# First projections of a two-block network: shift and scale by column blocks, three projection tiles on each feature

## The edit

The modulation weights are loaded by blocks of 128 shift and 128 scale columns (AWC) instead of by rows. Blocks 0 to 3 are multiplied and summed by TensorE alone (16 matmuls of one column), blocks 4 to 7 by eight small VectorE steps and two matmuls. Each feature is scaled as its block is ready. Three projection tiles run on each feature, the third with places and PSUM banks of its own. x is turned with three PSUM pairs in rotation, and copied by VectorE (six) and ScalarE (two). The issue of the tables on the DMA queue waits in addition for the third tile's last matmul, and the latent sums come after the V tile. The second pack of small vectors (PACKB) is loaded and turned later.

```diff
+    def bank_of(t):
+        return 4 if t == 2 else 2 * (t % 2)
...
+    def pe_three_tiles(high, low, made, before):
+
+        ts = range(3)
+        for k in range(DT - 1):
+            before(k)
+            pe.wait_ge(*made(k))
+            for t in ts:
+                pe_feature(t, k, high, low)
+        before(DT - 1)
+        pe.wait_ge(*made(DT - 1))
+        for t in (1, 0, 2):
+            pe_feature(t, DT - 1, high, low)
...
+    def sp_mod_columns(f):
+        if f < 4:
+            sp.wait_ge(*awk_loaded[f].at("x", f))
+        else:
+            sp.wait_ge(*ack_summed.at(f - 4))
+        for part in range(2):
+            src = d["ada_w"][0, :, part * DM + f * P:part * DM + (f + 1) * P].rearrange("(k p) n -> p k n", p=P)
+            sp.dma_start(AWC[:, f % 4, :, rows(part)], src).then_inc(*awk_loaded[f % 4].landed(f, part))
...
+        sp.wait_ge(*packs_clear.at("a"))
+        sp_pack(0)
+        for t in range(3):
+            sp_weights(t)
+            sp_mod_columns(t)
+        sp_mod_columns(3)
+        sp.wait_ge(*packs_clear.at("b"))
+        sp_pack(1)
+        for f in range(4, DT):
+            sp_mod_columns(f)
...
+    def pe_mod_columns(f):
+
+        if f >= 2:
+            pe.wait_ge(*mod_made.at(0, "sum", f - 2))
+        if f >= BY_PE:
+            pe.wait_ge(*awk_used.at(f, DT - 1))
+            for part in range(2):
+                last = pe.matmul(ps[:, 6 + f % 2, 2 * f + part:2 * f + part + 1], ACK[:, f % 2, rows(part)], ONEC[:, 0:1], start=True,
+                                 stop=True)
+        else:
+            if f == 0:
+                pe.wait_ge(*cs_made.at())
+                pe.wait_ge(*rcs_made.at())
+            pe.wait_ge(*awk_loaded[f % 4].at(f, 1))
+            for part in range(2):
+                for k in range(DT):
+                    last = pe.matmul(ps[:, 6 + f % 2, 2 * f + part:2 * f + part + 1], AWC[:, f % 4, k, rows(part)], CS[:, k:k + 1],
+                                     start=(k == 0), stop=(k == DT - 1))
+        last.then_inc(*ack_summed.up(f))
...
+        for f in range(DT):
+            pe.wait_ge(*x_copied(f))
+        pe_mod_columns(0)
+        pe_stay_awake(10, 0)
+        pe_mod_columns(1)
+        pe_stay_awake(10, 0)
...
+    def dve_scaled(f):
+
+        m = slice(f, f + DT + 1, DT)
+        dve.wait_ge(*ack_summed.at(f))
+        dve.tensor_tensor(MOD[:, m], ps[:, 6 + f % 2, 2 * f:2 * f + 2], col["ada_b"][:, m], ALU.add).then_inc(*mod_made.up(0, "sum", f))
+        dve.wait_ge(*mod_made.at(0, "sum", f))
+        dve.scalar_tensor_tensor(GS[:, 0, f:f + 1], MOD[:, DT + f:DT + f + 1], 1.0, col["norm_w"][:, f:f + 1], ALU.add,
+                                 ALU.mult).then_inc(*mod_made.up(0, "gain", f))
...
+        dve.scalar_tensor_tensor(T1[:, f % 2, :], X[:, f, :], GS[:, 0, f:f + 1], RCS[:, :], ALU.mult, ALU.mult).then_inc(
+            *n_scaled.up(0, f))
...
     def dve_modulate():
...
         dve_scaled(0)
...
         dve_scaled(1)
...
+        dve_lower(0)
+        for f in range(2, DT):
+            dve_scaled(f)
+            dve_lower(f - 1)
+            if f + 2 in range(BY_PE, DT):
+                dve_mod_sum(f + 2)
+        dve_lower(DT - 1)
...
     def act_modulate():
...
         for f in range(DT):
...
+            act.wait_ge(*n_scaled.at(0, f))
+            act.activation(HH[:, f, :], T1[:, f % 2, :], ACT.Identity, bias=MOD[:, f:f + 1]).then_inc(*n_high.up(0, f))
+            if f < 2:
+                act_high(f + 1)
...
     def sp_even_proj():
-        sp_weights(EVEN_PROJ[0])
-        sp_weights(EVEN_PROJ[1])
-        sp_weights(EVEN_PROJ[2])
-        sp.wait_ge(*x_copied.at(DT - 1))
+        for f in range(DT):
+            sp.wait_ge(*x_copied(f))
         sp.dma_start(d["spill"], X[:, :, :]).then_inc(*x_spilled.landed(0))
         for j, t in enumerate(EVEN_PROJ):
             if 0 < j < len(EVEN_PROJ) - 2:
                 sp_weights(t + 2)
             if j == 0:
-                sp.wait_ge(*ack_summed.at(1))
                 sp.wait_ge(*n_low.at(0, DT - 1))
+                sp.wait_ge(*w_used.at(2))
                 for i, (dst, n) in enumerate(((COSA, "cosA"), (SINA, "sinA"), (BLK, "blk64"), (COSB, "cosB"), (SINB, "sinB"))):
                     sp.dma_start(dst[:, :], const(n)).then_inc(*tables_in.landed(i))
...
+        def before(k):
+            for f in {0: (2,), DT - 1: ()}.get(k, (k + 2,)):
+                if f < DT:
+                    pe_mod_columns(f)
+            if k == DT - 1:
+                pe_packs()
+
+        pe_three_tiles(HH, HL, lambda k: n_low.at(0, k), before)
         for j, t in enumerate(EVEN_PROJ):
-            if j > 1:
+            if j > 2:
                 pe_tile(t, HH, HL, beside=lambda k: beside(j, k))
-            if 1 <= j < 4:
-                pe_latent_sums(j - 1)
+            if j == 3:
+                pe.wait_ge(*ev_act.at(EVEN_LAT[2]))
+                for c in range(3):
+                    pe_latent_sums(c)
...
     def act_even_proj():
-        act_two_tiles(EVEN_PROJ[0])
         act_modulate()
         act.wait_ge(*qk_gains.at())
+        act_high(3)
+        act.wait_ge(*x_spilled.at(0))
+        for c in (1, 0, 2):
+            act_latent(c)
```

More of the change, by code:

```diff
@@ L216, in build @@
     w_loaded = [signal("w_loaded0"), signal("w_loaded1")]
+    third_in = signal("third_in")
     w_high, w_low, w_used = signal("w_high"), signal("w_low"), signal("w_used")
@@ L221, in evicted, with w_in @@
         return (ev_act if tiles[t].gone == "act" else ev_dve).at(t)
+    def w_in(t):
+        return third_in if t == 2 else w_loaded[t % 2]
     def sp_weights(t):
-        if t >= 2:
+        if t > 2:
             sp.wait_ge(*w_low.at(t - 2))
@@ L227, in sp_weights @@
         for dst, src in tiles[t].pieces(raw):
-            sp.dma_start(dst, src).then_inc(*w_loaded[t % 2].landed(t))
+            sp.dma_start(dst, src).then_inc(*w_in(t).landed(t))
     def act_high(t):
         raw, high, _ = places(t)
-        user = t - 2
+        user = t - 2 if t > 2 else -1
         while user >= 0 and tiles[user].own:
             user -= 2
-        act.wait_ge(*w_loaded[t % 2].at(t))
+        act.wait_ge(*w_in(t).at(t))
         if user >= 0:
@@ L255, in pe_feature @@
             for h in range(2):
-                last = pe.matmul(ps[0:w.out, 2 * s + h, :], wt[:, k, :], x[:, k, halves(h)],
+                last = pe.matmul(ps[0:w.out, bank_of(t) + h, :], wt[:, k, :], x[:, k, halves(h)],
                                  start=(k == 0 and n == 0), stop=(k == w.kt - 1 and n == len(terms) - 1))
@@ L292, in build @@
     even_in, odd_in, second_in = d["even_w_in"][0], d["odd_w_in"][0], d["w_in_2"][0]
-    EVEN_LAT = [tile(cols(even_in, E_CQ + i * P)) for i in range(3)]
+    LAT_THIRD = own_places("LAT_THIRD", 35, 39, 43)
+    EVEN_LAT = [tile(cols(even_in, E_CQ + i * P), own=LAT_THIRD if i == 2 else None) for i in range(3)]
     EVEN_V = tile(cols(even_in, E_V))
@@ L483, in build @@
     XIN = place("XIN", 47, [P, TT, DM])
-    AWK, ACK = place("AWK", 79.5, [P, 4, 2 * DM]), place("ACK", 145.5, [P, 2 * DM])
-    XN = place("XN", 175.5, [P, DT, SEQ])
+    AWC, ACK = place("AWC", 79.5, [P, 4, DT, 2 * P]), place("ACK", 47, [P, 2, 2 * P])
+    SQJ, RC_SPOT, RCS = place("SQJ", 143.5, [P, 2, SEQ]), place("RC_SPOT", 151.5, [P, SEQ]), place("RCS", 203.5, [P, SEQ])
     MKW, MKA = place("MKW", 3, [P, 2, DM]), place("MKA", 11, [P, DM])
-    PACKA, PACKB = place("PACKA", 143.5, [P, P]), place("PACKB", 144, [P, P])
+    PACKA, PACKB = place("PACKA", 155.5, [P, P]), place("PACKB", 2.9375 + 48.0625, [P, P])
     rows_a = [("c", d["c"], 8), ("norm_w", d["norm_w"], 16), ("ada_b", d["ada_b"], 48),
@@ L509, in build @@
     ident_in, packs_in = signal("ident_in"), signal("packs_in")
-    x_in = [signal("x_in0"), signal("x_in1")]
     awk_loaded = [signal(f"awk_loaded{i}") for i in range(4)]
-    act_scaled = signal("act_scaled")
-    awk_used, ack_summed, sums_made, xn_made = signal("awk_used"), signal("ack_summed"), signal("sums_made"), signal("xn_made")
+    awk_used, ack_summed, sums_made = signal("awk_used"), signal("ack_summed"), signal("sums_made")
     packs_clear, packs_turned, cols_copied, cs_made = (signal("packs_clear"), signal("packs_turned"), signal("cols_copied"),
                                                        signal("cs_made"))
-    x_turned, x_copied, x_spilled, x_back = signal("x_turned"), signal("x_copied"), signal("x_spilled"), signal("x_back")
+    x_turned, x_spilled, x_back = signal("x_turned"), signal("x_spilled"), signal("x_back")
+    x_copied_act, rcs_made = signal("x_copied_act").steps("x", "rcs")
+    x_copied_dve = signal("x_copied_dve")
     mk_loaded = [signal("mk_loaded0"), signal("mk_loaded1")]
@@ L562, in dve_mod_gain, with x_copied, sp_pack @@
         dve.wait_ge(*mod_made.at(layer, "gain"))
+    BY_PE, BY_ACT = 4, (3, 5)
+    def x_copied(f):
+        return (x_copied_act if f in BY_ACT else x_copied_dve).at(f)
+    def sp_pack(pack):
```

(146 more changed lines are left out.)

## The program it belongs to

```python
def rms_norm(x, g):
    xf = x.astype(jnp.float32)
    y = xf * lax.rsqrt(jnp.mean(xf * xf, axis=-1, keepdims=True) + EPS)
    return (y * g.astype(jnp.float32)).astype(x.dtype)
...
    c_act = jax.nn.silu(c)
    for layer in range(DEPTH):
        mod = c_act @ ada_w[layer] + ada_b[layer]           # 1024 -> 3 x 1024
        shift, scale, gate = jnp.split(mod, 3, axis=-1)
        h = rms_norm(x, norm_w[layer]) * (1.0 + scale[:, None, :]) + shift[:, None, :]
        ...
        # layer 0: proj = h @ w_in, whose first tiles are cq (256 columns) and ckv (128)
    cq = rms_norm(cq, q_lora_norm)
    ckv = rms_norm(ckv, kv_lora_norm)
```

## Where the time went without the edit

| | us |
|---|---|
| median of 3 runs | 2331.66 (2328.37 to 2333.32) |
| profiled execution | 2328.58 |
| its span | 2327.3 |
| busy: TensorE, VectorE, ScalarE, GpSimd | 2258.5, 1410.2, 1045.0, 985.5 |

### Its profile

How to read it: one execution, slowest core, us unless ns; L and a number is a source line. 1 busy time by engine, 2 the same in 40 slices (tenths; PEclk the granted TensorE clock), 3 DMA queues, 4 the chain that set the end, 5 groups by cost and what they waited for, 6 DMA issues and landing times.

```text
span 2327.3 us, 29639 instructions
## 1 busy us (share of the span) xinstructions
PE 2258.5 (97%) x11342; PEld 1795.0 (77%) x11342; DVE 1410.2 (61%) x1784; ACT 1045.0 (45%) x1644; POOL 985.5 (42%) x674
## 2 busy tenths in 40 slices
PE   5999999999999999999999999999999999999998
PEld 5888755478888888866688677888878888888887
DVE  6256678668885275268845663442876666666665
ACT  5323265488883264357734562222333333333334
POOL 1111188546652138853122121122365555665551
PEclk9999999999999999999999999999999999999999
DMA  8255300010003133220031311132111111111111
GB/s 318 78 154 161 118 1 5 5 34 1 1 1 118 37 130 109 73 73 11 34 103 43 126 37 37 37 118 64 28 54 55 55 55 55 54 46 47 55 55 73
DMA packets 156385, 154.74 MB, mean 66 GB/s; under 512 B 12550, under 2 KB 141620, under 8 KB 154324
## 3 DMA queue, kind: packets, MB, share of 16 engines
q1 hardware_dynamic: 156244, 152.84, 21.1%
HBM read 128.05 MB, written 20.97 MB: 64 GB/s over the span
## 4 chain that ended last, share of the span: by engine, by line
PE 84%; ACT 5%; DVE 4%; issue 3%; POOL 2%; DMA 1%; SPq 0%; ACTq 0%; DVEq 0%; POOLq 0%
PE ps L256 29%; PE ps L3219 15%; PE ps L3236 9%; PE ps L1946 6%; PE ps L1366 3%; PE ps L1377 2%; PE ps L1165 2%; PE ps L2256 2%; PE ps L2239 2%; PE ps L2225 2%; PE ps L1188 2%; PE ps L1175 1%; PE ps L1348 1%; POOL WSL L3136 1%; ACT B_PR L1249 1%
## 5 line engine op out<-in xcount | busy, mean ns | idle before, releaser
L243 POOL TENSOR_TENSOR WL<-WR,WH 128x1024 fp32r<-128x1024 f32 (+2 forms) x71 | 163.9, 2309 | 656.2 <-ACT WH L238 656.0
L256 PE MATMUL ps<-HH,WH 128*128 128x512 f32 (+2 forms) x880 | 279.8, 399 | 0.4 <-issue 0.3
L256 PE MATMUL ps<-HL,WH 128*128 128x512 f32 (+2 forms) x880 | 273.6, 392 | 0.0
L256 PE MATMUL ps<-HH,WL 128*128 128x512 f32 x848 | 263.2, 392 | 0.0
L3449 DVE TENSOR_TENSOR XF<-ps,XF 128x1024 f32<-128x1024 f32 x168 | 201.6, 1220 | 32.5 <-PE ps L3236 25.9
L3219 PE MATMUL ps<-HC,WSH 128*128 128x512 f32 x640 | 197.1, 389 | 0.0
L256 PEld LDWEIGHTS ps<-HL,WH 128*128 128x128 f32 (+2 forms) x880 | 164.0, 186 | 37.7
L256 PEld LDWEIGHTS ps<-HH,WH 128*128 128x128 f32 (+2 forms) x880 | 160.2, 187 | 38.1 <-issue 5.3
L256 PEld LDWEIGHTS ps<-HH,WL 128*128 128x128 f32 x848 | 160.5, 189 | 34.2
L3136 POOL TENSOR_TENSOR WSL<-WSR,WSH 128x512 fp32r<-128x512 f32 x100 | 131.4, 1314 | 107.5 <-ACT WSH L3130 107.5
L3130 ACT ACTIVATE WSH<-WSR 128x512 fp32r<-128x512 f32 x100 | 62.9, 629 | 218.2 <-POOL WSR L3118 218.2
(11 more groups left out here) (460 smaller groups left out, 5309.6 us busy)
## 6 DMA issues: line engine op xcount, KB each, us to landing
WS<-in_w_ffn_in SPq DMA_DIRECT2D x44, 512.0 KB, 5.1
MKW<-in_ada_w SPq DMA_DIRECT2D x32, 512.0 KB, 4.1
spill<-X SPq DMA_DIRECT2D x3, 4096.0 KB, 13.9
OW<-in_w_ffn_out SPq DMA_DIRECT2D x22, 512.0 KB, 3.6
WR<-in_w_in SPq DMA_DIRECT2D x19, 512.0 KB, 3.8
WR<-in_even_w_in SPq DMA_DIRECT2D x17, 512.0 KB, 4.1
AWK<-in_ada_w SPq DMA_DIRECT2D x8, 1024.0 KB, 9.3
X<-spill SPq DMA_DIRECT2D x2, 4096.0 KB, 13.6
```

Source lines behind the costliest of these rows:

```text
L243: pool.tensor_tensor(low[:, :, :], raw[:, :, :], high[:, :, :].bitcast(F32), ALU.subtract).then_inc(*w_low.up(t))
L256: last = pe.matmul(ps[0:w.out, 2 * s + h, :], wt[:, k, :], x[:, k, halves(h)], start=(k == 0 and n == 0), stop=(k == w.kt - 1 and n == len ...
```

## A guess before measuring

The chain, nearly all TensorE: tiles end about 86 us, idle 12.5, V 10.9, three sums at 1.7, near 115 against 104.57, 10 us later with little absorbed. Forecast 2341 us, range 2331 to 2350.

## Timing with the edit

Change in run time: +1.0%.

| | before | after |
|---|---|---|
| median, us | 2330.93 | 2355.50 |
| lowest to highest, us | 2328.37 to 2333.32 | 2350.73 to 2357.41 |
| profiled execution, us (its span) | 2328.58 (2327.3) | 2357.41 (2356.1) |
| busy of TensorE, us | 2258.5 | 2281.0 |

The ratio is 1.0103, 95% interval 1.0082 to 1.0123: slower by 24.6 us. The forecast was 2341, with 2350 as the upper bound.

A forecast was written before the change was run, and what follows sets the result against it.

The forecast's parts named there:

- the end of the three tiles: Prologue, three projection tiles run on each feature: predicted to end at about 86 us.
- TensorE's idle time before V: Between the third tile and V, whose weights queue behind the tables: TensorE idles some 12.5 us.
- The first projection matmul: Start of the three tiles, after three TensorE column blocks of 3.4 to 6.6 us each: about 46 us, gain 7.
- The other term: Inside the three tiles: fourth block, four short ones and VectorE's pace (eight sums near 3 us per feature) add about 7 us.
- A second term: After the V tile: three latent sums at 1.7 us each.
- Little is absorbed: After the last latent sum: nearly all later work is TensorE's, so little of the 10 us delay is absorbed.
- The way to the other side: Prologue: first blocks at full clock, faster transfers; start gains 13 us, wait costs 7, about 2328 us; faster 0.15.

## Review

### Why the prediction was wrong

The direction was right and the size was not: 10 us were forecast, 24.6 were measured. The prediction added up to 114.5 us for the end of the last latent sum, against 104.57 before; it was 127.14. Of the 12.6 us in between, about 8.8 are the end of the three tiles, 1.1 TensorE's idle time before V, 1.8 a V tile at a lower clock and 1.0 the sums; the narrow tile behind them took 2.4 us more than before.

**The main cause of the slowdown was seen, and sized nearly rightly.** It is TensorE's idle time before the V tile. The prediction said that the weights of the V tile would stand on the DMA queue behind the tables and behind a new wait for the third tile's last matmul, and that TensorE would idle 12.5 us. It idled 13.7 us: five table issues from 94.85 to 97.1, 7.67 us until the weights had landed, 1.06 on ScalarE, 2.35 on GpSimd. With these weights alone sent earlier, the kernel took 2342.89 us instead of 2355.50. That is 12.6 of the 24.6 us, and it is the largest single part. What the new wait guards is the place of the smallest table (BLK, 64 KB), which lies over the third tile's low weights; the other four tables and V's weights waited with it.

**The step that failed is the end of the three tiles, put at about 86 us.** It was at 94.8, and both of its terms were mis-sized. The first projection matmul was put at about 46 us, a gain of 7; it ran at 49.10, a gain of 4.1. The prediction priced a column block at 3.4 to 6.6 us from rows at either clock, but did not add up the path, and left out the idle transposes between the blocks: blocks of 3.85, 4.17 and 6.62 us and two stretches of idle transposes of 3.83 and 4.48 stand one behind the other from 26.31 to 49.24 us. With the transposes taken out, the three blocks took 20.54 us in place of 14.64 and the start moved by only 2.5 us. The granted clock was 0.50 all through them, against 0.67 and 0.50 with the transposes, so it is the clock more than the number of instructions that prices this stretch. With all eight blocks made by VectorE instead, the first projection matmul ran at 44.24 us and the tiles ended at 92.4, 2.4 us earlier; two of VectorE's steps were 2 us longer there than the others.

The other term, "about 7" for the extra work inside the tiles, was near 13: from 49.1 to 94.8 is 45.7 us, against 8 x 4.1 for the matmuls. In the trace 4.4 us of it are waits for VectorE's low parts, 3.5 the fourth column block, 2.1 the first feature at a lower clock (6.32 in place of 4.25) and 1.4 the four short block sums. VectorE's eight steps on a block were put at near 3 us and took 3.91 (0.28 for the first, then about 0.52 from one to the next), which with two passes of 1.20 and 1.28 and two small steps gives 6.69 us for a feature where TensorE needs 4.6. The Trainium skill says why in "VectorE: DVE Perf Modes", section "The TRN2 errata": operations that read SBUF pay a fixed cost per instruction, and many small tiles pay it each time. The trace agrees: one step on 2048 columns took 2.35 us in the kernel before, and eight steps on 256 columns took 3.91. With seven of the eight steps left out (on top of the early V weights and the sums apart, see below), the waits for the low parts vanished and the time fell from 2338.26 to 2334.76, by 3.5 us.

**A second term was too small: the latent sums.** The change moved them from single places between tiles into one stretch, and the prediction counted them at 1.7 us each, as they had run alone, and put nothing for the tile behind. In one stretch they took 6.07 us, and the narrow tile behind them 9.78 in place of 7.42. With the V weights early, spreading the sums again brought the time from 2342.89 to 2338.26, 4.6 us, and the narrow tile from 9.59 to 7.42. A low clock left over from the idle time before V does not explain it: with the V weights early that idle time was 0.97 us, and the granted clock was still 0.66 in the stretch of the sums and the narrow tile.

**What the medians add up to:** 12.6 (V weights), 4.6 (sums in one stretch), 3.5 (VectorE's small steps), and 4.2 left over the 2330.6 us of before. The last is what TensorE does in addition within the tiles, less the head start of 4 us: the fourth column block (3.46 us), four block sums of 0.34, the first two features of 5.8 instead of 4.25 us, and 0.9 of waiting before V. That last part is read from the trace and was not isolated by a run. Each difference is one of medians whose runs spread over 6 to 9 us; by the means the first three are 13.2, 3.6 and 3.0. The first is far beyond that spread. The other two are not clear of it by the times alone, and rest on the rows as well.

**"Little is absorbed" held.** The later parts of the modulation (VectorE steps that wait for weights on the queue, 200 to 270 us) did not take any of it back; the distance went from 24.9 us at the first rope exchange to 26.6 behind them. The way to the other side, that the first blocks run at full clock and that transfers go faster and hide half of the wait, did not occur: the clock was 0.67 and 0.50 in the blocks' stretches, and from the first table's issue to the landing of the weights it took 10.0 us, where the prediction had 8.5.

### What to carry to other kernels

When a transfer is given one more wait, look at what stands behind it on the same queue and not only at the transfer itself; here one wait for a place in memory delayed weights that did not need it. When work moves to an engine that is "idle", write its whole serial path out, with the clock that such work had in the rows, before counting a head start. Cutting a sum into small column blocks buys early results with VectorE time, so the pace per feature has to be compared with TensorE's pace beforehand.

### What the runs showed of the hardware

TensorE's records fill 10.00 of 10 us in 40 to 50 us of the changed kernel, and yet the granted clock there was 0.50, the 1.2 GHz level; what ran was one-column matmuls and 128-column transposes of float32. It varies between executions: in 30 to 40 and 40 to 50 us the changed kernel had 0.67 and 0.50, and the run with VectorE's sums cut short, with the same instructions in that stretch, 0.50 and 0.67. In the 512-column matmuls that followed it rose to 1.00 in every run. The Trainium skill, "TensorE: Matmul & The Clock Gate", part 1, has the throttled state as the default that activity releases. The trace shows both levels, and here the lower one stood beside records that filled the stretch.

Three groups of 16 records with one column cost 1.68 us each when dense matmuls stood between them, and 6.07 to 7.90 us together in one stretch, with 2 us more on the tile behind.

VectorE's sums that ran beside a GpSimd operation were stretched. With all column blocks on VectorE, two of 56 steps took 2.45 and 2.47 us instead of 0.49. In the kernel before, of two equal steps on 1024 columns the first took 1.28 us; the second, from 40.4 to 43.7 us, took 3.38, beside two GpSimd operations (39.5 to 45.9) that took 3.09 and 3.34 us instead of 2.35. In the changed kernel no column step fell beside one, and all 28 took 0.48 or 0.49. This is read from the times; no run isolates it.

The column blocks were fetched in runs of 512 bytes at about 290 GB/s, with the DMA share at 0.9 or more; the rows of x before them moved at 400 to 415. No wait of TensorE or VectorE for a block stands in the trace, so it cost nothing here.
